# Tanh and exponential of a recurrent layer moved behind the gates' sigmoids on ScalarE

### Which function is being tuned?

```python
u = h @ w_in                                   # 1024 -> 2 x 1536
xb, gate = u[..., :1536], u[..., 1536:]
xc = causal_depthwise_conv(xb, conv_w, conv_b) # 4 taps
r = sigmoid(block_diag_linear(xc, wa, ba))     # 12 blocks of 128 x 128
i = sigmoid(block_diag_linear(xc, wx, bx))
log_a = -8.0 * r * softplus(-a_param)
a = exp(log_a)
mult = sqrt(-expm1(2.0 * log_a))
hs = scan(h = a * h + mult * (i * xc))         # along the tokens
x = x + (hs * silu(gate)) @ w_out
```

### What was edited?

ScalarE takes the two tanh and the two exponentials of a group at the end of its step `gates`, where they stood at the head of `input_gate`; the four counts that they add to `act_out` move with them. The convolution's joins leave out these four where it runs beside a gate group. VectorE's explicit wait for them in `input_gate` goes. The high and low splits of a gate chunk cover its first 512 columns instead of all 1024.

```diff
--- before.py
+++ after.py
@@ -142,8 +142,8 @@
     "x": {},
     "taps": {"act_out": 4},
     "conv": {"vec": 12, **SPLIT},
-    "gates": {},
-    "input_gate": {"act_out": 5, "vec": 4},
+    "gates": {"act_out": 4},
+    "input_gate": {"act_out": 1, "vec": 4},
     "scan": {"vec": 3},
     "lru_gate": {"act_out": 4},
     "gate_mul": {"vec": 4, **SPLIT},
@@ -342,6 +342,11 @@
 def build(nc, stream, xT, vecs, consts, positions, outT):
     steps = schedule()
     n_chunks = sum(delta(x)["chunk"] for x in steps)
+    half_filled, first_chunk = set(), 0
+    for item in steps:
+        if isinstance(item, Step) and item.kind == "gates":
+            half_filled.add(first_chunk)
+        first_chunk += delta(item)["chunk"]
     assert stream.shape[0] == n_chunks + AHEAD
 
     ctx = ExitStack()
@@ -528,10 +533,20 @@
 
         block = ctx.enter_context(nc.Block())
 
+        def since_taps(step):
+
+            if step.kind != "conv":
+                return 0
+            return INCS["taps"]["act_out"] + (INCS["gates"]["act_out"] if step.args.get("beside") else 0)
+
         def norm_banks(T):
 
             own = 4 * (T.fixed["turn"] % 2)
             return bank[own], bank[own + 1]
+
+        def used_columns(T, n):
+
+            return CW // 2 if not T.loops and T.fixed["chunk"] + n in half_filled else CW
 
         def wait(eng, s, value):
 
@@ -999,7 +1014,8 @@
                     for _, var, per in T.loops:
                         loaded = var * (16 * per["chunk"] // RING) + loaded
                     act.wait_ge(raw_loaded[slot], loaded)
-                    A.activation(w_hi[:, slot, :], w_raw[:, slot, :], ACT.Copy).then_inc(hi_ready, 1)
+                    w = slice(0, used_columns(T, n))
+                    A.activation(w_hi[:, slot, w], w_raw[:, slot, w], ACT.Copy).then_inc(hi_ready, 1)
 
             def join(step):
 
@@ -1011,7 +1027,7 @@
                 if T.fixed["turn"] > 0:
                     wait(act, evacuated, T.value("turn", -4 if late else 0, 4))
                 for s, name in ((vec, "vec"), (a_lo, "a_lo"), (act_out, "act_out"), (a_hi, "a_hi")):
-                    wait(act, s, T.value(name, -4 if step.kind == "conv" and name == "act_out" else 0))
+                    wait(act, s, T.value(name, -since_taps(step) if name == "act_out" else 0))
 
             def banks(n, plus=0):
                 act.wait_ge(bank_ready, T.value("turn", 4 * plus + n + 1, 4))
@@ -1137,15 +1153,15 @@
                         banks(2 * q + n)
                         A.activation(halves(to[:, q, :]), in_order(bank[set_ + 2 * q + n][:, :]), ACT.Sigmoid,
                                      bias=vec_t[:, bias + first + q:bias + first + q + 1]).then_inc(evacuated, 1)
-
-            def input_gate(step):
-                first = 4 * step.args["b"] + 2 * step.args["half"]
                 if first == 0:
                     act.wait_ge(rates_v, RATES_V)
+                act.wait_ge(evacuated, T.value("turn", 4, 4))
                 for to, scale, func in ((g_t, rate, ACT.Tanh), (g_d, rate_m2, ACT.Exp)):
                     for q in range(2):
                         A.activation(to[:, q, :], g_r[:, q, :], func, scale=scale[:, first + q:first + q + 1])\
                             .then_inc(act_out, 1)
+
+            def input_gate(step):
 
                 act.wait_ge(vec, T.value("vec", 2))
                 A.activation(g_t, g_t, ACT.Sqrt, scale=-1.0).then_inc(act_out, 1)
@@ -1379,7 +1395,8 @@
                 for n, slot in list(split_slots(T, step))[which]:
 
                     dve.wait_ge(hi_ready, T.value("chunk", n + 1))
-                    V.tensor_tensor(w_lo[:, slot, :], w_raw[:, slot, :], w_hi[:, slot, :].bitcast(F32),
+                    w = slice(0, used_columns(T, n))
+                    V.tensor_tensor(w_lo[:, slot, w], w_raw[:, slot, w], w_hi[:, slot, w].bitcast(F32),
                                     ALU.subtract).then_inc(lo_ready, 1)
 
             def join(step):
@@ -1390,7 +1407,7 @@
                 if T.fixed["turn"] > 0:
                     wait(dve, evacuated, T.value("turn", -4 if late else 0, 4))
                 for s, name in ((vec, "vec"), (a_lo, "a_lo"), (act_out, "act_out"), (a_hi, "a_hi")):
-                    wait(dve, s, T.value(name, -4 if step.kind == "conv" and name == "act_out" else 0))
+                    wait(dve, s, T.value(name, -since_taps(step) if name == "act_out" else 0))
 
             def banks(n, plus=0):
                 dve.wait_ge(bank_ready, T.value("turn", 4 * plus + n + 1, 4))
@@ -1561,7 +1578,7 @@
                     for n in range(4):
                         if tap == 1:
 
-                            acted(n + 1 - 4)
+                            acted(n + 1 - since_taps(step))
                         else:
                             got(4 * (tap - 2) + n + 1)
                         col = V_CW + (CONV1 - 1 - tap) * LT + 4 * b + n
@@ -1573,8 +1590,6 @@
 
             def input_gate(step):
                 blk = 4 * step.args["b"] + 2 * step.args["half"]
-                acted(4)
-
                 V.scalar_tensor_tensor(out=g_d, in0=g_d, scalar=1.0, in1=g_t, op0=ALU.add,
                                        op1=ALU.mult).then_inc(vec, 1)
 
```

### Where does the old version spend its time?

One profiled execution on the slowest core, in us unless ns is written; L12 is line 12 of the kernel. 1 busy time (PEld: TensorE's weight loads), 2 busy tenths in 40 slices (PEclk: granted clock), 3 DMA queues, 4 the chain that ended last, 5 costly groups with the idle time before them and its releaser, 6 DMA issues.

```text
span 2169.8 us, 27883 instructions
## 1 busy us (share of the span) xinstructions
PE 2139.7 (99%) x10180; PEld 1853.8 (85%) x10190; DVE 1292.5 (60%) x1866; ACT 833.5 (38%) x1162; POOL 1.4 (0%) x6
## 2 busy tenths in 40 slices
PE   9999999999999999999999999999999999999998
PEld 8787878878888888888888888888888888888887
DVE  8878785768665536656553555665446555553545
ACT  5776574645333313233321323443322234222222
POOL 0000000000000000000000000000000000000000
PEclk9999999999999999999999999999999999999998
DMA  5233222213222232333323323222332233233332
GB/s 180 96 108 98 87 78 78 78 64 117 78 89 87 97 104 100 98 106 97 107 90 115 97 97 107 88 78 81 106 105 98 86 111 114 97 97 107 101 102 78
DMA packets 59512, 211.67 MB, mean 98 GB/s; under 512 B 6737, under 2 KB 7121, under 8 KB 59281
## 3 DMA queue, kind: packets, MB, share of 16 engines
q1 hardware_dynamic: 59040, 208.83, 29.4%
q0 software_dynamic: 224, 1.31, 0.2%
q10 hardware_dynamic: 144, 0.12, 0.0%
HBM read 208.14 MB, written 2.10 MB: 97 GB/s over the span
## 4 chain that ended last, share of the span: by engine, by line
PE 81%; DVE 3%; ACT 2%; issue 1%; DVEq 0%; ACTq 0%
PE bank L673 24%; PE bank L675 24%; PE bank L674 24%; PE bank L668 2%; PE bank L669 2%; PE bank L670 2%; PE bank L853 1%; PE bank L903 1%; PE bank L845 1%; ACT arena L1156 1%; ACT arena L1218 0%; DVE w_lo L1382 0%; PE bank L826 0%; PE bank L931 0%; PE bank L827 0%
## 5 line engine op out<-in xcount | busy, mean ns | idle before, releaser
L1382 DVE TENSOR_TENSOR w_lo<-w_raw,w_hi 128x1024 fp32r<-128x1024 f32 x387 | 466.6, 1222 | 682.2 <-ACT w_hi L1002 681.0
L1002 ACT ACTIVATE w_hi<-w_raw 128x1024 fp32r<-128x1024 f32 x387 | 402.6, 1053 | 848.6 <-PE bank L675 812.2
L673 PE MATMUL bank<-h_hi,w_hi 128*128 128x512 f32 x1788 | 683.3, 382 | 8.9 <-DVE w_lo L1382 3.6
L675 PE MATMUL bank<-h_hi,w_lo 128*128 128x512 f32 x1788 | 679.1, 380 | 0.0
L674 PE MATMUL bank<-h_lo,w_hi 128*128 128x512 f32 x1788 | 679.1, 380 | 0.0
L673 PE MATMUL bank<-y_hi,w_hi 128*128 128x512 f32 x1048 | 399.2, 381 | 5.3 <-DVE w_lo L1382 3.4
L674 PE MATMUL bank<-y_lo,w_hi 128*128 128x512 f32 x1048 | 398.1, 380 | 0.0
L675 PE MATMUL bank<-y_hi,w_lo 128*128 128x512 f32 x1048 | 398.0, 380 | 0.0
L673 PEld LDWEIGHTS bank<-h_hi,w_hi 128*128 128x128 f32 x1788 | 339.0, 190 | 60.5 <-DVE w_lo L1382 7.9
L674 PEld LDWEIGHTS bank<-h_lo,w_hi 128*128 128x128 f32 x1788 | 339.1, 190 | 48.6 <-issue 1.4
L675 PEld LDWEIGHTS bank<-h_hi,w_lo 128*128 128x128 f32 x1788 | 338.9, 190 | 47.8
(11 more groups left out here) (236 smaller groups left out, 1494.4 us busy)
## 6 DMA issues: line engine op xcount, KB each, us to landing
w_raw<-in_stream SPq DMA_DIRECT2D x389, 512.0 KB, 3.3
x<-in_x_t SPq DMA_DIRECT2D x8, 256.0 KB, 7.1
out_t<-x SPq DMA_DIRECT2D x8, 256.0 KB, 2.2
arena<-in_consts POOLq DMA_DIRECT2D x1, 1024.0 KB, 5.2
w_raw<-in_stream SPq DMA_DIRECT2D x2, 256.0 KB, 4.5
arena<-in_positions POOLq DMA_DIRECT2D x1, 256.0 KB, 6.0
vec_t<-in_vecs ACTq DMA_DIRECT2D x1, 112.5 KB, 3.3
ident<-in_consts SPq DMA_DIRECT2D x1, 64.0 KB, 6.8
```

Of the source, the lines that this page charges most:

```text
L673: pe.matmul(out, w_hi[:, slot, w], streamed(a_h), start=first, stop=False)
L675: mm = pe.matmul(out, w_lo[:, slot, w], streamed(a_h), start=False, stop=last)
L1002: A.activation(w_hi[:, slot, :], w_raw[:, slot, :], ACT.Copy).then_inc(hi_ready, 1)
L1382: V.tensor_tensor(w_lo[:, slot, :], w_raw[:, slot, :], w_hi[:, slot, :].bitcast(F32), ALU.subtract).then_inc(lo_ready, 1)
```

### What were the times without the change?

| What | Profile before |
|---|---|
| median of 3 runs | 2170.46 us |
| the profiled execution, its span | 2171.6 us, 2169.8 us |
| TensorE matmuls busy | 2139.7 us (99%) |
| VectorE, ScalarE busy | 1292.5 us (60%), 833.5 us (38%) |
| TensorE's waits in the recurrent layer, 55 to 230 us | 1.6, 3.6, 1.1, 1.8, 3.1 us |
| the 1.8 us wait is for | VectorE's y_lo |
| granted clock, 80 to 100 us and 200 to 220 us | 0.89, 0.91 |
| granted clock, 140 to 200 us | 1.00 |

### What did the forecast say?

TensorE, busy 99% of the span, was taken as the bound: -2.5 us in groups 0 and 1, +5.5 in 2, +8 in 4, +1 in 5, less about 2.5, given as +9.5 us; forecast 2179.5 us, range 2173 to 2184.

### What happened to the run time?

Change in run time: +0.5%.

With the change the kernel takes 2181.22 us (median of 4 runs, 2180.09 to 2181.68); before, measured beside it, it took 2170.32 us. The ratio is 1.005 with a 95% interval of [1.0038, 1.0062]: slower by about 11 us. The profiled execution's span is 2179.6 us against 2169.8 us, so 9.8 us more. The execution profiled before took 2171.6 us, 1.3 us above the median, and the one profiled after 2181.44 us; a difference of about 1 us between stages of these two profiles is therefore not firm.

A forecast was written before the change was run, and what follows sets the result against it.

The forecast's parts named there:

- the two stages that lose: TensorE behind gate groups 2 and 4: delayed gate multiplications cost +5.5 us and +8 us, each with its clock drop.
- The other outcome that the forecast named: Multiplications' delay hides behind weights already split; 2.5 us and a 2.7 us clock drop saved, 2165 us; faster: 0.08.
- the reason of the loss: Groups 2, 4, 5: the multiplication's join now includes tanh and exp, so multiplications start about 6.7 us later.
- the gain in groups 0 and 1: First two gate groups run about 2.5 us earlier, as VectorE's input gate no longer waits 2.01 us; half splits save 0.6.
- the wait of 3.6 us stays: TensorE's 3.6 us wait in the recurrent layer remains, because VectorE's chain still ends late.
- the end of the layer: Group 5 loses +1 us in the sum; about 2.5 us comes off because later evacuations no longer bind.

### Why was the prediction right, and where its steps missed?

The forecast was 2179.5 us (2173 to 2184), slower; measured were 2181.22 us. Its sum was +9.5 us, which on the 2170.46 us before makes 2180.0 us rather than 2179.5.

**The main cause.** ScalarE and VectorE work in program order, so what is moved forward on ScalarE delays all that stands behind it. In gate groups 2, 4 and 5 the product with the activated gate follows the sigmoids: VectorE multiplies, ScalarE copies the high halves, VectorE subtracts the low ones, and TensorE's next operands and the next weight split come behind that. VectorE's multiplications wait for the moved work through their join, ScalarE's copies through their place in its order. Putting tanh, table load and exp (3.9 us) ahead of this chain made the kernel slow: with the move left out in these three groups alone the kernel took 2168.07 us instead of 2181.22, and with the move made only there, 2181.61 us. The Trainium skill, on the page "Perfetto Trace Analysis", section "Tensor Engine Instruction (MATMUL, LD_WEIGHTS)", calls ScalarE, VectorE and GpSimd strict FIFO; the trace agrees: with VectorE's multiplications freed of the wait, the high-half copies beside group 2 still started at 118.29 us, with the exp's end at 118.39, though they needed nothing of it and all their inputs had been ready since 114.1 us.

**Right: the two stages that lose.** The forecast gave +5.5 us to the stretch behind group 2 and +8 us to that behind group 4, clock drops included. Measured were +5.2 and +9.24 us. It had the multiplications start about 6.7 us later; they waited 6.91 us in each of the three groups. The wait for the first low half behind group 4 was forecast at about 7 us and was 7.9 us, up from 1.8. In group 2 the agreement is partly luck: the forecast's own parts, some 4 us of delay and a clock drop of 2.7 us, make 6.7 and not 5.5 us, and measured were a wait of 3.25 us and about 1.9 us of slower clock. The other outcome that the forecast named, a delay hidden behind weights already split, is excluded by these waits.

**Missed in part: the reason of the loss.** The forecast put it down to one thing, the join that makes VectorE's multiplications wait for the four new counts. With that join relaxed and the order on ScalarE kept, the kernel still took 2175.34 us: 5.9 us of the loss went with the join, and 7.3 us stayed with the order on ScalarE, where the high-half and weight copies queue behind the exp. In group 2 the order alone brings VectorE's low halves 4.0 us later and the join about another 2 us. Relaxing the join would not have saved the change.

**Mis-sized: the gain in groups 0 and 1.** Forecast were 2.5 us, and in the profile after TensorE reached group 2 only 1.5 us earlier. The input gate of group 0 did start 3.0 us earlier (71.07 to 68.04 us), but the evacuation behind it came only 1.7 us earlier (76.77 to 75.09 us). The difference is the table load of the square root. Before, the square root followed the exp directly, and its table load lay in VectorE's first two operations; now weight copies stand between, and the load comes behind the wait for VectorE. ScalarE in group 0, before (first line) and after:

```profile
70.95 1.28 ACT L1151 ACT_TABLE_LOAD   x1
...
64.57 1.56 ACT L1018 ACTIVATE w_hi<-w_raw 128x1024 fp32r<-128x1024 f32 x2
70.62 1.28 ACT L1167 ACT_TABLE_LOAD   x1 [4.48 <-DVE arena L1597]
71.91 1.06 ACT L1167 ACTIVATE arena<-arena 128x1024 f32<-128x1024 f32 x1
```

VectorE's next weight split waited 1.69 us for its high half there instead of 0.33 us, before (first line) and after:

```profile
75.62 1.23 DVE L1382 TENSOR_TENSOR w_lo<-w_raw,w_hi 128x1024 fp32r<-128x1024 f32 x1 [0.33 <-ACT w_hi L1002]
...
73.95 1.23 DVE L1399 TENSOR_TENSOR w_lo<-w_raw,w_hi 128x1024 fp32r<-128x1024 f32 x1 [1.69 <-ACT w_hi L1018]
```

TensorE's own 1.5 us is that of one profile: with the same steps ahead of group 2, but other clocks, it reached that group 2.7 us earlier (the move in groups 0, 1 and 3 only) and 4.8 us earlier (the join relaxed), while the evacuation came 1.6 and 2.0 us earlier there. The Trainium skill, on the page "ScalarE: Activation LUTs", section "What ACT_TABLE_LOAD costs", counts 1283 ns for a load and about 1380 ns more for a drain, 2.66 us in all. The load agrees (1.28 us); the drain is not in these rows, where the square root starts 0.01 us after the load's end, and the measurement decides.

**Right: the wait of 3.6 us stays.** It was 3.62 us before and 3.63 us after. TensorE's next product starts with the evacuation that VectorE does, and the weights it then lacks come at the end of VectorE's same row of work (scan, twelve convolution operations, four low halves), so starting earlier moves both ends alike.

**Wrong: the end of the layer.** The forecast had +1 us in group 5 and another -2.5 us because later evacuations would no longer bind. The two short waits for an evacuation of 1.6 and 1.1 us did go (0.3 us is left of the second), but the first lies ahead of group 2, in the gain that was already counted for groups 0 and 1. In group 5 no net loss shows: TensorE's last wait was 3.2 us against 3.1 before. The join does cost there, as with it relaxed this wait was 2.0 us; from the group's first gate matmul to the end of that wait it took 31.9 us before, 31.8 after and 30.7 with the join relaxed, and what in the change makes up for it is not shown. Behind that wait the clock held, where before some eight matmuls ran at 0.63 us, some 1.7 us of the 2.5 us won back from group 5 to the end. Stage by stage the forecast was off by between 0.3 and 1.2 us in both directions, and in the sum by 0.3 us (+9.5 against +9.8 us in the profiles): that it came so close is partly luck.

### What carries over to other kernels?

Before moving work forward on an engine that runs in order, list what stands behind it in that engine's queue and who waits for that: the wait that goes away at one place (14.2 us in six input gates here) can come back larger at the next (20.7 us ahead of three multiplications). A counter that a general join reads is moved with the work, so look at every join between the old place and the new. And an activation function that is split from its neighbour by other work can bring its table load behind a wait, where it had been hidden.

### What did the runs show of the hardware that was not expected?

The same idle time of TensorE did not always cost the same clock. Ahead of the same matmul, at 95 to 97 us, it sat idle for 3.62 or 3.63 us in all six profiles; the granted clock of 80 to 100 us was then 0.89 before, 0.86 after, 0.92 and 0.89 with the move in groups 0, 1, 3 and in 2, 4, 5 only, 0.93 with the half splits alone, and 1.00 with the join relaxed. Behind the wait 11 matmuls of 0.63 us followed before, 12 after, 7 and 11 with the two partial moves, 7 with the half splits alone and none with the join relaxed. Behind the wait of 3.1 us before, at 210 us, the clock fell, and behind that of 3.2 us after, at 222 us, it did not. What decides it these runs don't show. As such matmuls start 0.43 us apart instead of 0.21 us, the clock behind one wait makes a difference of up to about 2.6 us between single profiles.
